# Second part's S5 gate products moved into its state-space stage, with ten results kept in DRAM and row steps spread from the first selection on

### What does this kernel compute?

```python
D_MODEL, SEQ, S5_WIDTH, PEER_HEADS, PEER_TOPK = 2048, 512, 1024, 8, 16

def _layer(x, c, h0, buf, start_pos, lw):
    ...
    h = _rmsnorm(x, g1) * (1.0 + sc1) + sh1
    z = h @ w_in
    u_a, u_b, z_ga, z_gb = jnp.split(z, [S5_WIDTH, S5_WIDTH + POOL_WIDTH, S5_WIDTH + POOL_WIDTH + D_MODEL], axis=-1)
    y_a, s_re, s_im = _s5_branch(u_a, h0, ...)          # complex diagonal scan over time, then GELU and GLU
    ...
    y_b, new_buf = _pool_branch(u_b, buf, start_pos, w_pool, pool_scale)
    merged = jax.nn.sigmoid(z_ga) * (y_a @ p_a) + jax.nn.sigmoid(z_gb) * (y_b @ p_b)
    x = x + gt1 * (merged @ w_o)
    h2 = _rmsnorm(x, g2) * (1.0 + sc2) + sh2
    x = x + gt2 * _peer(h2, w_q, keys, u_tab, v_tab)

def _peer(x, w_q, keys, u_tab, v_tab):
    ...  # per head: scores, top 16 per half, top 16 of their sums -> expert (n, 128 indices), softmax gate
    act = jax.nn.gelu(jnp.einsum('nd,nkd->nk', xc, u_tab[ec]).astype(jnp.float32), approximate=False)
    return jnp.einsum('nk,nkd->nd', gc * act, v_tab[ec])
```

### Which lines change?

The 16 products of the second part's S5 gate (`w_in` slabs `KD` to `2*KD - 1`) run in its state-space stage, a second one beside each unit. ScalarE keeps their sigmoids: four in a free region, ten through two staging tiles to DRAM and back after the last unit, and two stay in the staging tiles. One row step is done after each head of the first selection but the first, and two after each of the 16 units; 16 instead of 48 are left in the gate stage. 183 instead of 176 row steps are done when the dense stretch begins. The buffer that shares its place with a tile of the state-space stage is opened by row number `AFTER_S5`.

```diff
 REST_EX, REST_SUMS = H0 + 256, BT + 256
 HID = (HT, E)
+ZA_STAGE = MG + KD * NP[1]
+ZA_KEPT, ZA_SPILLED = 4, 10
 OWN_SUM = E + 4096
...
 PAIRS_A = S5_PAIR + 2 * (CHUNKS + 1) + 3 + 4 * KD + 2
 PAIRS_WQ = (PAIRS_A, PAIRS_A + 2 * HEADS + 2 * CHUNKS + 2 + KD + 2 + 4)
-READ_IN_B, PRODUCTS_TO_OUT = 162, 322
+READ_IN_B, PRODUCTS_TO_OUT = 162 + KD, 322
 KEYS_TURN, GT2_TURNS = (7, 4), (8, 12)
...
 head_ready keys_laid expand_ready xn_ready dve_stood gt2_ready x1_saved gt2_saved late_ready late_exp slots_laid
 onehot_ready g_made g_read h_read gate_done sum_read dense_done buf_used act_ready gelu_ready acc_ready fin_in
-fin_sum fin_row fin_out rows_made fold_read block_made block_read""".split()
+fin_sum fin_row fin_out rows_made fold_read block_made block_read za_in""".split()
 
...
 
 
-AFTER_S5 = 0
+IN_HEADS = HEADS - 1
+IN_UNIT = 2
+AFTER_S5 = IN_HEADS + IN_UNIT * NB * CHUNKS
 AFTER_POOL = AFTER_S5 + 8
 AFTER_PB = AFTER_POOL + 16
-AFTER_ZA = AFTER_PB + 48
+AFTER_ZA = AFTER_PB + 16
 AFTER_OUT = AFTER_ZA + 32
...
 BUFFER_OF, BUFFER_USES, BUFFER_BEFORE = [], [], []
 for _n in range(STEPS_END + LAST_STEPS):
-    _open = [0, 1, 2] + ([3, 4] if _n >= AFTER_HOTS else []) + ([5] if _n < U_END[2] else [])
+    _open = [0, 1, 2] + ([3, 4] if _n >= AFTER_HOTS else []) + ([5] if AFTER_S5 <= _n < U_END[2] else [])
     _last = {_r: max([_k for _k in range(_n) if BUFFER_OF[_k] == _r], default=None) for _r in _open}
...
         g_full = [ctx.enter_context(nc.semaphore(f"g_full{j}")) for j in range(2)]
         g_stored = [ctx.enter_context(nc.semaphore(f"g_stored{j}")) for j in range(2)]
+        za_stored = [ctx.enter_context(nc.semaphore(f"za_stored{j}")) for j in range(2)]
+        za_rows = nc.dram_tensor("za_rows", (ZA_SPILLED, P, TP), F32).ap()
         x1_rows = nc.dram_tensor("x1_rows", (3, P, D), F32).ap()
...
         def sig(p, j):
             return V(PH + NP[p] * (2 + j), NP[p])
+
+        za_stage = [V(ZA_STAGE + TP * j, TP) for j in range(2)]
+        za_spilled = ((CT, 0, KW), (US, KW, ZA_SPILLED))
+
+        def za_gate(m):
+
+            n = m - ZA_KEPT
+            if n < 0:
+                return V(QT + TP * m, TP)
+            if n >= ZA_SPILLED:
+                return za_stage[n % 2]
+            return V(CT + TP * n, TP) if n < KW else V(US + TP * (n - KW), TP)
 
...
                         whole(w_ada, SH2 + m)
                     whole(w_in, 2 * KD + m)
+                    if p == 1:
+                        whole(w_in, KD + m)
                 for m in range(4):
...
                 branch_b_done = used["product_done"].n
                 for i in range(8):
-                    whole(w_in, KD + 2 * i)
                     if p == 0:
+                        whole(w_in, KD + 2 * i)
                         whole(w_ada, SC2 + 8 + i)
-                    whole(w_in, KD + 2 * i + 1)
+                        whole(w_in, KD + 2 * i + 1)
                     half(w_pa, i)
...
                             main16(hT[p])
                             next_in(c, unit)
+                            main16(hT[p])
                         s5_out(unit, L)
...
                 pe.wait_ge(s["ya_ready"], p + 1)
                 for m in range(8):
-                    main16(hT[p])
                     if p == 0:
+                        main16(hT[p])
                         ada()
-                    main16(hT[p])
+                        main16(hT[p])
                     main8(yaT[p])
...
             done("ub_ready")
 
+            def za_out(m):
+
+                n = m - ZA_KEPT
+                if n >= 2:
+                    act.wait_ge(za_stored[n % 2], 16 * (n // 2))
+                read(za_stage[n % 2] if n >= 0 else za_gate(m), ACT.Sigmoid)
+                if 0 <= n < ZA_SPILLED:
+                    act.wait_ge(s["acc_free"], acc.n + 2)
+                    act.dma_start(za_rows[n], za_stage[n % 2]).then_inc(za_stored[n % 2], 16)
+
+            def za_back():
+
+                act.wait_ge(s["s5_done"], 2)
+                for j in range(2):
+                    act.wait_ge(za_stored[j], 16 * (ZA_SPILLED // 2))
+                for at, lo, hi in za_spilled:
+                    act.dma_start(V3(at, hi - lo, TP), za_rows[lo:hi].rearrange("k p n -> p k n")
+                                  ).then_inc(s["za_in"], 16)
+
             def s5(p):
...
                             ada(SH2 + NB * c + b)
                         read(mT[p][:, NB * c + b, :], ACT.Sigmoid)
+                        if p == 1:
+                            za_out(NB * c + b)
                         if b == 2:
...
                 z = V(UA, KW * NP[p])
                 fn(z, z, ACT.Gelu).then_inc(s["z_ready"], 1)
+                if p == 1:
+                    za_back()
                 for m in range(KW):
...
                         ada(SC2 + i)
                 for i in range(8):
-                    if i > 1:
-                        act.wait_ge(s["piece_done"], pieces.n)
-                    read(sig(p, 2 * (i % 2)), ACT.Sigmoid)
                     if p == 0:
+                        if i > 1:
+                            act.wait_ge(s["piece_done"], pieces.n)
+                        read(sig(p, 2 * (i % 2)), ACT.Sigmoid)
                         ada(SC2 + 8 + i)
-                    read(sig(p, 2 * (i % 2) + 1), ACT.Sigmoid)
+                        read(sig(p, 2 * (i % 2) + 1), ACT.Sigmoid)
                     for j in range(2):
...
                         if b == 0 and c > 0:
                             outputs(uaT[p][:, :, L * c - L:L * c], L)
+                        if p == 1:
+                            steps(IN_HEADS + IN_UNIT * (NB * c + b + 1))
 
...
                     if p == 1:
                         steps(AFTER_POOL + m + 1)
+                if p == 1:
+                    dve.wait_ge(s["za_in"], 16 * len(za_spilled))
+                    dve.wait_ge(s["acc_free"], READ_IN_B)
                 for i in range(8):
-                    acc.step(2)
+                    if p == 0:
+                        acc.step(2)
                     for j in range(2):
-                        gated(2 * i + j, j, sig(p, 2 * (i % 2) + j))
+                        gated(2 * i + j, j, sig(p, 2 * (i % 2) + j) if p == 0 else za_gate(2 * i + j))
                     if p == 1:
-                        steps(AFTER_PB + 6 * (i + 1))
+                        steps(AFTER_PB + 2 * (i + 1))
                 pieces.step(32)
...
             for hd in range(HEADS):
                 head(hd, 0)
+                steps(min(hd, IN_HEADS))
             for r in range(4):
```

### What did one profiled run look like?

One profiled execution on the slowest core, in us unless ns is written; L12 is line 12 of the kernel. 1 busy time (PEld: TensorE's weight loads), 2 busy tenths in 40 slices (PEclk: granted clock), 3 DMA queues, 4 the chain that ended last, 5 costly groups with the idle time before them and its releaser, 6 DMA issues.

```text
span 4072.5 us, 50915 instructions
## 1 busy us (share of the span) xinstructions
PE 3708.0 (91%) x21387; PEld 3131.3 (77%) x21387; DVE 2501.6 (61%) x4074; ACT 301.4 (7%) x767; POOL 760.5 (19%) x627
## 2 busy tenths in 40 slices
PE   6899799999997889969995779999998998999998
PEld 4677577777786778867884668888787887888887
DVE  3319920012489985676888867666667666666665
ACT  1010010011000010001001210000000000000000
POOL 1000000000000012242232224222323222232321
PEclk9899899999998899989997999999999999999999
DMA  9564345475342259998777889999999999999996
GB/s 327 220 252 177 127 169 187 175 258 198 136 145 99 87 230 400 421 377 329 300 310 261 289 314 421 421 421 421 418 421 416 421 421 401 421 421 421 419 403 263
DMA packets 204459, 1254.17 MB, mean 308 GB/s; under 512 B 19991, under 2 KB 53263, under 8 KB 53942
## 3 DMA queue, kind: packets, MB, share of 16 engines
q1 hardware_dynamic: 84631, 611.24, 38.7%
q0 software_dynamic: 85360, 613.98, 36.9%
q10 hardware_dynamic: 34240, 25.69, 2.0%
HBM read 1224.65 MB, written 26.54 MB: 307 GB/s over the span
## 4 chain that ended last, share of the span: by engine, by line
PE 39%; DMA 37%; DVE 19%; issue 4%; POOL 1%; ACT 0%; DVEq 0%; SPq 0%; POOLq 0%; ACTq 0%
PE banks L596 27%; DMA arena<-peer_v,arena 23%; DMA arena<-peer_u,arena 12%; PE banks L892 6%; DVE arena L1299 3%; DVE arena L1289 2%; PE banks L619 2%; PE banks L578 1%; DMA arena<-w_ada 1%; DVE arena L1961 1%; POOL arena L526 1%; PE banks L921 1%; DVE arena L1587 1%; DVE arena L1958 1%; DVE arena L1597 0%
## 5 line engine op out<-in xcount | busy, mean ns | idle before, releaser
L892 PE MATMUL banks<-arena 128*128 128x256 f32 x8192 | 1801.3, 382 | 78.5 <-DVE arena L1985 59.0
L892 PEld LDWEIGHTS banks<-arena 128*128 128x128 f32 x8192 | 1567.7, 192 | 304.4 <-issue 87.8
L596 PE MATMUL banks<-arena 128*128 128x256 f32 (+1 forms) x6432 | 1524.8, 398 | 11.5 <-DMA arena<-w_out 6.2
L596 PEld LDWEIGHTS banks<-arena 128*128 128x128 f32 x6432 | 1225.6, 192 | 276.3 <-issue 12.5
L1299 DVE SCALAR_TENSOR_TENSOR arena<-arena 128x2048 f32<-128x2048 f32 x285 | 670.1, 2351 | 384.6 <-DMA arena<-peer_v,arena 382.9
L1289 DVE SCALAR_TENSOR_TENSOR arena<-arena 128x2048 f32<-128x2048 f32 x288 | 654.5, 2291 | 231.7 <-DMA arena<-peer_u,arena 226.6
L526 POOL DMA_INDIRECT arena<-peer_u,arena x288 | 410.7, 1426 | 1921.7 <-DVE arena L1289 898.0
L526 POOL DMA_INDIRECT arena<-peer_v,arena x288 | 324.5, 1127 | 815.2 <-DVE arena L1299 739.8
L578 PE MATMUL banks<-arena 128*128 128x128 f32 (+4 forms) x413 | 73.2, 311 | 90.4 <-DVEq L1270 42.1
L1165 ACT ACTIVATE arena<-banks 128x256 f32<-128x256 f32 x128 | 48.8, 384 | 1392.4 <-PE banks L892 1392.4
L986 ACT ACTIVATE arena<-banks 128x288 f32<-128x288 f32 (+1 forms) x160 | 63.6, 398 | 1020.1 <-PE banks L596 1008.2
(11 more groups left out here) (275 smaller groups left out, 1624.5 us busy)
## 6 DMA issues: line engine op xcount, KB each, us to landing
arena<-peer_ut SPq DMA_DIRECT2D x128, 1024.0 KB, 9.3
arena<-peer_vd SPq DMA_DIRECT2D x128, 1024.0 KB, 9.1
arena<-w_ada SPq DMA_DIRECT2D x96, 1024.0 KB, 7.2
arena<-w_in SPq DMA_DIRECT2D x96, 1024.0 KB, 4.9
arena<-w_out SPq DMA_DIRECT2D x32, 1024.0 KB, 9.0
arena<-peer_wq SPq DMA_DIRECT2D x32, 1024.0 KB, 4.8
arena<-w_proj_b SPq DMA_DIRECT2D x16, 1024.0 KB, 5.1
arena<-w_proj_a SPq DMA_DIRECT2D x16, 1024.0 KB, 8.1
```

The source lines that it names most:

```text
L596: last = mm(out, w, src[:, b, :], start=k == 0, stop=k == len(blocks) - 1)
L892: last = mm(dense_out(m), slab16[j][:, k, :], rows[:, k, :], start=k == 0, stop=k == KD - 1)
```

### What were the times without the change?

| | |
|---|---|
| Time, median of 3 runs | 4076.47 us (4075.48 to 4081.98) |
| Span of the profiled execution | 4072.5 us |
| TensorE busy | 3708.0 us (91%) |
| VectorE busy | 2501.6 us (61%) |
| ScalarE busy | 301.4 us (7%) |
| GpSimd busy | 760.5 us (19%) |
| DMA moved | 1254.17 MB, mean 308 GB/s |
| Chain that ended last, by engine | PE 39%, DMA 37%, DVE 19%, issue 4% |

### What was expected?

It took VectorE to bound the state-space stage, and DMA, with TensorE close behind, the gate stage and dense stretch. Gate -115, state-space +92, first selection +10, dense stretch -12 sum to -25 us: 4052 us, 8 in 10 between 4028 and 4078.

### Did it help?

New time over old: 0.9841, so faster.

The changed kernel takes 4011.86 us (median of 4 runs, 4009.65 to 4013.78) against 4075.97 us before (4 runs on the same chip): a ratio of 0.9841 with a 95% interval of 0.9828 to 0.9855, 64 us less. The forecast was 4052 us, between 4028 and 4078.

What follows compares the result with a forecast made beforehand.

Steps and rivals of the forecast that it cites:

- The side: Whole kernel: faster by over 0.2% with chance 0.77, within 0.2% 0.10, slower 0.13.
- Two terms of the sum: State-space stage, forecast to grow by 92 us, and gate stage, forecast to lose about 115 us.
- The step that failed: Second state-space stage: TensorE about 272 us, VectorE 259 us plus gaps, nearly balanced; stage taken as 278 us, plus 92.
- The handover: State-space stage: the two engines hand work to each other at each pair of units; stage taken as 278 us.
- The second mis-sized term: Second gate stage: 27 MB left at 404 to 420 GB/s, about 65 us; the stage loses about 115 us.
- TensorE in the gate stage of before: Gate stage before the change: 24 weight slabs at 7.56 us make 181 us, little behind full DMA.
- The strongest way to the other side: State-space stage: TensorE keeps its 0.86 clock, products near 8.7 us, stage about 310 us, kernel 4084 us; no separate chance.
- Row steps in the first selection: First selection: seven row steps add 16 us to VectorE, of which about 10 us will show.
- Seven rows fewer in the dense stretch: Dense stretch: seven fewer 1 MB rows at 2.5 us each; about 12 us of the 17 come back.
- The DRAM copies of the gates: State-space stage: the extra DMA fits easily, with a spill of 1.3 MB each way; no time charged.

### Why was the prediction wrong?

The kernel became 64 us faster where 25 us were forecast. The side was right, and so was the plan of moving work from a stage full of DMA to one with room. Two terms of the sum were mis-sized, by 27 and 13 us, which is the difference; with the first, the engine that sets the state-space stage was also wrong.

**Main cause of the outcome.** The state-space stage, held by VectorE, had room on TensorE and on DMA at once; the gate stage was held by DMA with TensorE close behind. The change moves 16 products and 32 row steps (a VectorE instruction on a gathered 1 MB tile of table rows) from the second to the first. The state-space stage grew by 64.9 us, which is the row steps alone, and everything from its end to the first output product shrank by 127.7 us. That it takes both moves is shown by making each alone: with only the products moved the kernel took 4106.9 us, with only the row steps moved (these 32 and the seven put into the first selection) 4102.6 us, both slower than the 4075.9 us before, and with both 4011.9 us.

| moved | state-space stage | its end to the first output product |
|---|---|---|
| nothing | 188.3 us | 295.1 us |
| products | 249.6 us | 259.0 us |
| row steps | 253.1 us | 262.1 us |
| both | 253.2 us | 167.4 us |

In the first column the additions overlap: +61.3 and +64.8 us make +64.9 together. In the second they unlock each other: -36.1 and -33.0 us alone, -127.7 us together. With the products gone DMA still holds the stretch, and with the rows gone TensorE does, busy 221.3 of 221.5 us.

**The step that failed: the state-space stage, forecast at 278 us (92 more than before), measured 253.2 us (64.9 more).** The prediction gave TensorE "32 products at 7.56 us plus some 30 us" of small state products, 272 us, more than VectorE's 259, and added 6 us because the engines "hand work to each other at each pair of units". So it took TensorE for the limit, and it priced TensorE too high. The 7.56 us are the distance between the starts of two products in the output projection, where 0.65 us of transpositions and other small products stand between them. In the state-space stage, with the products alone moved, two products back to back took 14.01 us, 7.0 us each. In all the products took 221.0 us there, not 242 (the last of the 32 runs past the stage's end), and the small ones 25.0, not 30; the whole stage took 249.6 us with TensorE as its limit. The handover costs nothing that shows: the row steps alone give 253.1 us and both together 253.2 us, so the stage is the larger of the two, not the larger plus something. And the larger is VectorE's. Its side also came out under the forecast of 259 us plus gaps: the 32 row steps added 70.7 us of busy time, not 73, since they start 2.21 us apart, and the 6.0 us that VectorE waited for TensorE before went away, as the row steps gave TensorE the time to be ready.

**The second mis-sized term: the gate, forecast at -115 us, measured -127.7 us.** The prediction took what the code loads for the gate, 27 MB, to load within the gate's own stretch, 65 us, against 180 us before. The stretch took 53 us at 420 GB/s, which is 22 MB, so about 5 MB were loaded ahead of it, into the ring of weight slabs and the row buffers; the GLU ahead of the pooling branch moves 388 GB/s, where it moved 294 before (1.3 MB of that are the kept gates). Counted over the pooling branch and the gate together, as one stretch full of DMA, the sum comes closer: 78 us at 413 GB/s and 180 us at 405 GB/s before, 105 MB; 76 us at 415 GB/s and 53 us at 420 GB/s after, 54 MB. The 51 MB between them are, within 1 MB, the 32 gathered row tiles and the 16 weight slabs (48 times 1.05 MB), and at the 417 GB/s of after they take 123 of the 129 us by which the two became shorter; the other 6 us are the better rate.

The prediction also priced TensorE in the gate stage of before too high, with 24 products at 7.56 us, 181 us. With only the row steps moved, the 32 products of pooling branch and gate filled 221.5 us without a gap, 6.9 us each, so 24 of them are 166 us against the 180 us of DMA. That TensorE stood close behind holds all the same, as only 33.0 us came back there.

**The strongest way to the other side did not come.** It was that TensorE keeps the low granted clock of the state-space stage, 0.86, and sets the stage at about 310 us. The granted clock is 0.98 there in the changed kernel, in which TensorE waits 9.8 us; it was 0.85 with 41 us of waits before and 0.78 with 87 us of waits when only the row steps were moved.

**What was right.** Row steps in the first selection: 10 us forecast, 12.3 us measured. Seven rows fewer in the dense stretch: 12 us forecast, 13.0 us measured, and 15.7 us between the kernels with and without them. The DRAM copies of the gates, for which the prediction charged nothing, left no mark: the waits of these stages name none for them, and the stages in which they run have the length that VectorE's row steps and the DMA of rows and slabs explain. The change without them was not tried.

### What carries over to other kernels?

Read two limits in a stage, the one that holds it and the one just behind, and move work only to where both have room: here either half of the move alone made the kernel slower, and both together took 64 us off. For a stage shared by two engines in a pipeline with buffers, try the larger of their sums and nothing on top, which held here (249.6 and 253.1 us alone, 253.2 us together), and price an instruction from a place with the same neighbours, not from a distance between starts that has other work in it. For a stretch full of DMA, count bytes over all neighbouring stretches that are full, since prefetch shifts the loads across their borders.

### What did the runs show of the hardware?

The mean granted clock of TensorE in the state-space stage goes with how TensorE is fed there: 0.85 before (one product for each unit, 41 us of waits), 0.78 with only the row steps added (87 us of waits), 0.99 with only the products added and 0.98 with both (under 10 us of waits). Inside the stage it changes between two levels. Before the change, a product that began at 1360.61 us, right after a wait of 3.0 us, took 9.6 us: the clock reads 0.50 from 1362 to 1365 us and 1.00 from 1368 us on. With both moves it reads 1.00 from 1311 to 1400 us, with TensorE busy all the time, and two products take 14.1 us. The Trainium skill, "TensorE: Matmul & The Clock Gate", section "What's actually happening", says that the clock has two levels, 1.2 and 2.4 GHz, and that a monitor of how busy TensorE has been recently picks one; the readings of 0.50 and 1.00 agree with that.

So a product put beside another cost less there than one takes by itself. With the row steps alone, the 15 products of the stage took 136.4 us, 9.1 us each; with both moves, some 30 products took 216.7 us, 7.2 us each. The 15 more added 80 us, 5.3 us each, where a product in a packed stretch takes 7.0 us: the products that were there became shorter.

The full stretches held 405 to 420 GB/s with row gathers and weight slabs mixed. The Trainium skill, "DMA: Bandwidth & Descriptors", section "Where 436 GB/s comes from", puts the ceiling of the ports at 435 GB/s; the 420 GB/s of the dense stretch are 97% of it.
